# Modulating x alone ahead of a retention layer, with the context's tiles and a copy moved beside the query projection

**Profiler page.** One profiled execution on the slowest core, in us unless ns is written; L12 is line 12 of the kernel. 1 busy time (PEld: TensorE's weight loads), 2 busy tenths in 40 slices (PEclk: granted clock), 3 DMA queues, 4 the chain that ended last, 5 costly groups with the idle time before them and its releaser, 6 DMA issues.

```text
span 2578.5 us, 39413 instructions
## 1 busy us (share of the span) xinstructions
PE 2436.4 (94%) x16664; PEld 2148.9 (83%) x16664; DVE 1457.6 (57%) x2496; ACT 1145.4 (44%) x2155; POOL 78.2 (3%) x56
## 2 busy tenths in 40 slices
PE   8997999999999997999998997999999999998999
PEld 8986888889999995989996755687787689998999
DVE  7766554465665565556646997533333533246665
ACT  6553222346565564546544253432232333345554
POOL 0012222000000000000000000000000000000000
PEclk9998999999999997999999998999999999999999
DMA  6322544535354541334442200222322232124443
GB/s 249 143 98 95 181 176 179 196 131 180 115 188 163 195 175 69 129 133 156 168 158 78 96 17 22 76 82 74 114 78 77 84 145 82 67 99 162 164 171 141
DMA packets 49312, 329.40 MB, mean 128 GB/s; under 512 B 5360, under 2 KB 6512, under 8 KB 15344
## 3 DMA queue, kind: packets, MB, share of 16 engines
q1 hardware_dynamic: 46944, 320.19, 34.5%
q10 hardware_dynamic: 2192, 6.69, 0.7%
HBM read 325.80 MB, written 1.05 MB: 127 GB/s over the span
## 4 chain that ended last, share of the span: by engine, by line
PE 85%; DVE 10%; ACT 3%; issue 1%; DMA 0%; SPq 0%; ACTq 0%; DVEq 0%
PE psum L367 66%; DVE conv L2340 3%; PE psum L1514 2%; PE psum L935 2%; PE psum L1165 2%; PE psum L1154 2%; PE psum L1162 2%; PE psum L2459 1%; PE psum L1505 1%; DVE piece_lo L355 1%; DVE rstd L1669 1%; ACT piece_hi L333 1%; PE psum L941 1%; PE psum L1761 1%; PE psum L2447 1%
## 5 line engine op out<-in xcount | busy, mean ns | idle before, releaser
L355 DVE TENSOR_TENSOR piece_lo<-ring,piece_hi 128x512 fp32r<-128x512 f32 (+1 forms) x1100 | 713.2, 652 | 793.3 <-ACT piece_hi L333 779.6
L333 ACT ACTIVATE piece_hi<-ring 128x512 fp32r<-128x512 f32 (+1 forms) x1100 | 654.6, 599 | 933.7 <-PE psum L367 923.9
L367 PE MATMUL psum<-modulated_hi,piece_hi 128*128 128x512 f32 (+1 forms) x1152 | 398.7, 346 | 16.0 <-DVE modulated_lo L1715 8.9
L367 PE MATMUL psum<-x_hi,piece_hi 128*128 128x256 f32 x1392 | 396.1, 285 | 7.5 <-DVE piece_lo L355 3.6
L367 PE MATMUL psum<-modulated_lo,piece_hi 128*128 128x512 f32 (+1 forms) x1152 | 394.4, 342 | 0.0
L367 PE MATMUL psum<-modulated_hi,piece_lo 128*128 128x512 f32 (+1 forms) x1152 | 394.1, 342 | 0.0
L367 PE MATMUL psum<-x_lo,piece_hi 128*128 128x256 f32 x1392 | 393.1, 282 | 0.0
L367 PE MATMUL psum<-x_hi,piece_lo 128*128 128x256 f32 x1392 | 392.8, 282 | 0.0
L367 PEld LDWEIGHTS psum<-x_hi,piece_hi 128*128 128x128 f32 x1392 | 265.8, 191 | 11.9 <-issue 5.5
L367 PEld LDWEIGHTS psum<-x_lo,piece_hi 128*128 128x128 f32 x1392 | 265.7, 191 | 0.7 <-issue 0.5
L367 PEld LDWEIGHTS psum<-x_hi,piece_lo 128*128 128x128 f32 x1392 | 265.7, 191 | 0.0
(11 more groups left out here) (399 smaller groups left out, 3822.9 us busy)
## 6 DMA issues: line engine op xcount, KB each, us to landing
ring<-in_w_ada SPq DMA_DIRECT2D x48, 1024.0 KB, 4.8
ring<-in_w SPq DMA_DIRECT2D x44, 1024.0 KB, 4.8
ring<-in_gu SPq DMA_DIRECT2D x44, 1024.0 KB, 4.8
ring<-in_w_ret SPq DMA_DIRECT2D x24, 1024.0 KB, 4.8
ring<-in_w_in SPq DMA_DIRECT2D x23, 1024.0 KB, 4.8
ring<-in_w SPq DMA_DIRECT2D x32, 704.0 KB, 4.0
ring<-in_down SPq DMA_DIRECT2D x32, 704.0 KB, 4.1
ring<-in_w_kv SPq DMA_DIRECT2D x16, 1024.0 KB, 4.8
```

The costliest lines, as they stand in the source:

```text
L333: act.activation(k.piece_hi[p % PIECES][:, 0:hi - lo], k.ring[s % RING][:, lo:hi], ACT.Copy).then_inc(*m.up("piece_hi"))
L355: dve.tensor_tensor(k.piece_lo[p % PIECES][:, 0:hi - lo], k.ring[s % RING][:, lo:hi], k.piece_hi[p % PIECES][:, 0:hi - lo].bitcast(F32), A ...
L367: ins = pe.matmul(out, l, r, start=start and q == 0, stop=stop and q == 2)
```

**Timings so far.**

- time, median of 3 (lowest to highest): 2582.54 us (2581.53 to 2582.72)
- the profiled execution: 2580.07 us, span 2578.5 us
- busy share PE / PEld / DVE / ACT: 94% / 83% / 57% / 44%
- mean granted TensorE clock: 0.975
- chain that ended last, by engine: PE 85%, DVE 10%, ACT 3%

**Computes.**

```python
hx = modulate(x, norm_mix[i], sh_m, sc_m)
hc = modulate(h_ctx, norm_mix[i], csh_m, csc_m)
# retention_mixer
def project(h, rope):
    q, k, v, g = jnp.split(h @ w_in, [H * dk, 2 * H * dk, 2 * H * dk + H * dv], axis=-1)
...
qc, kc, vc, gc = project(hc, False)
qx, kx, vx, gx = project(hx, True)
...
sc_f = retention_state(kc, vc, lg_f, False)
```

**Modification.**

`NormByStream` treats x's columns of the 8 tiles first (`act`, `dve`), with a reciprocal over 256 columns. The context's reciprocal, its tiles and the copy of x are handed out one step after each piece of the queries' slabs (`act_context`, `dve_context`, `dve_copy`). The queries wait for x's tiles; the keys get a wait of their own on the context's tiles, by which their first slab is taken tile by tile.

```diff
--- before.py
+++ after.py
@@ -1716,6 +1716,76 @@
         ins.then_inc(*m.up("norm_dve", f"{self.name}.lo{t}"))
 
 
+class NormByStream(Norm):
+
+
+    def __init__(self, *args, **more):
+        super().__init__(*args, **more)
+        self.ready_both = [f"{self.name}.lo_c{t}" for t in range(DT)]
+
+    def label(self, what, t, s):
+        return f"{self.name}.{what}{'' if s else '_c'}{t}"
+
+    def act(self):
+        k, act = self.k, self.k.act
+        act.activation(k.eps[:, 3:4], k.eps[:, 2:3], ACT.Sqrt)
+        self.act_square(len(self.units) - 1)
+        self.act_root()
+        for t in range(DT):
+            self.high_of(t, 1)
+
+    def dve(self):
+        self.inverse_of(1)
+        for t in range(DT):
+            self.scale_of(t, 1)
+            if t:
+                self.low_of(t - 1, 1)
+        self.low_of(DT - 1, 1)
+
+    def act_context(self):
+        for _ in range(3):
+            yield
+        for t in range(DT):
+            self.high_of(t, 0)
+            yield
+
+    def dve_context(self):
+        self.inverse_of(0)
+        yield
+        for n in range(DT + 4):
+            if n < DT:
+                self.scale_of(n, 0)
+            if n >= 4:
+                self.low_of(n - 4, 0)
+            yield
+
+    def inverse_of(self, s):
+        k = self.k
+        k.dve.wait_ge(*k.m.at(f"{self.name}.std"))
+        w = k.rstd[:, s * T:s * T + T]
+        k.dve.reciprocal(w, w).then_inc(*k.m.up("norm_dve", f"{self.name}.inverse{s}"))
+
+    def scale_of(self, t, s):
+        k, dve, c = self.k, self.k.dve, self.part(t, s)
+        dve.wait_ge(*k.m.at(f"{self.name}.inverse{s}"))
+        if not s:
+            dve.wait_ge(*k.m.at(self.label("hi", t, 1)))
+        dve.scalar_tensor_tensor(self.slot(t, T), self.src(t)[:, c], self.gain(t, s), k.rstd[:, c], ALU.mult,
+                                 ALU.mult).then_inc(*k.m.up("norm_dve", self.label("n", t, s)))
+
+    def high_of(self, t, s):
+        k, act = self.k, self.k.act
+        act.wait_ge(*k.m.at(self.label("n", t, s)))
+        act.activation(at(self.split.hi, t, self.n)[:, self.part(t, s)], self.slot(t, T), ACT.Identity,
+                       bias=self.shift(t, s)).then_inc(*k.m.up("norm_act", self.label("hi", t, s)))
+
+    def low_of(self, t, s):
+        k, dve, c = self.k, self.k.dve, self.part(t, s)
+        dve.wait_ge(*k.m.at(self.label("hi", t, s)))
+        dve.scalar_tensor_tensor(at(self.split.lo, t, self.n)[:, c], self.slot(t, T), self.shift(t, s), at(self.split.hi, t, self.n)[:, c].bitcast(F32),
+                                 ALU.add, ALU.subtract).then_inc(*k.m.up("norm_dve", self.label("lo", t, s)))
+
+
 def of_tiles(a, n):
 
     return lambda t: a[:, t * n:(t + 1) * n] if isinstance(t, int) else a[:, t.start * n:t.stop * n]
@@ -2148,13 +2218,13 @@
         k.dve.tensor_tensor(self.Mx.lo[:, :], self.Kall[:, :], self.Mx.hi[:, :].bitcast(F32), ALU.subtract).then_inc(*m.up("mem_dve", "mem.lo"))
 
 
-def modulation(k, name, src, split, ns, layer, gain, part, source=None, **more):
+def modulation(k, name, src, split, ns, layer, gain, part, source=None, kind=Norm, **more):
 
     i = 2 * layer + (gain == "norm_ffn")
     gm = k.gains[:, 16 * i:16 * i + 16]
     col = (lambda t, s: 2 * t + s) if ns == 2 else (lambda t, s: 2 * t + 1)
     of = of_tiles(src, ns * T)
-    return Norm(k, name, ns * T, EPS6, split, of, lambda t, s: gm[:, col(t, s):col(t, s) + 1], lambda t, s: mod(k, layer, part, col(t, s), 1),
+    return kind(k, name, ns * T, EPS6, split, of, lambda t, s: gm[:, col(t, s):col(t, s) + 1], lambda t, s: mod(k, layer, part, col(t, s), 1),
                 streams=ns, source=source, **{"squared": lambda ts: tiles(of(ts), ns * T), **more})
 
 
@@ -2387,10 +2457,10 @@
         behind = k.top
         self.out_hi, self.out_lo = k.place("out_hi", 16 * T, gates_at, F32R), k.place("out_lo", 4 * 2048, values_at, F32R)
         k.top = behind
-        self.mod = modulation(k, "rt.in", R, self.hm, 2, 1, "norm_mix", 0, source=source)
+        self.mod = modulation(k, "rt.in", R, self.hm, 2, 1, "norm_mix", 0, source=source, kind=NormByStream)
         x, both = feature(self.hm, 2 * T, T, T), feature(self.hm, 2 * T)
         self.LQ = Linear(k, "rt.q", M_RQ, x, T, ready=self.mod.ready, freed=["dn01.done"])
-        self.LK = Linear(k, "rt.k", M_RK, both, 2 * T, freed=["rt.q.out3"])
+        self.LK = Linear(k, "rt.k", M_RK, both, 2 * T, ready=self.mod.ready_both, freed=["rt.q.out3"])
         self.LV = Linear(k, "rt.v", M_RV, both, 2 * T, kind="tokens", freed=["rt.k.out3"])
         self.LG = Linear(k, "rt.g", M_RG, x, T, freed=["rt.v.out7"], depth=3)
         self.dist, self.rope = R[:, 0:12 * T], R[:, 12 * T:16 * T]
@@ -2477,8 +2547,8 @@
 
         def take_q(r, res):
             act.activation(at(self.QX, r, 512), res, ACT.Copy).then_inc(*m.up("out_act", f"rt.q.out{r}"))
-        act_linear(k, self.LQ, take_q)
-        act.wait_ge(*m.at("rt.x"))
+        act_linear(k, self.LQ, take_q, self.mod.act_context())
+        after(k, act, "rt.x", self.mod.ready_both[-1])
         act.dma_start(self.rope, k.dram["rope"]).then_inc(*m.up("load_rope", "load.rope", 16))
         act.dma_start(self.dist, k.dram["dist"]).then_inc(*m.up("load_dist", "load.dist", 16))
         for slot, (L, j) in enumerate(self.linears):
@@ -2507,7 +2577,7 @@
             act.activation(self.w_[2], self.w_[1], ACT.Ln).then_inc(*m.up("ret_act", "rt.ln"))
         if slot in (7, 9, 11, 13):
             h = (slot - 7) // 2
-            after(k, act, *([f"rt.sw{h - 1}"] if h else ["load.dist", "rt.lg", "rt.turned_k1", f"rt.in.lo{DT - 1}"]))
+            after(k, act, *([f"rt.sw{h - 1}"] if h else ["load.dist", "rt.lg", "rt.turned_k1", self.mod.ready_both[-1]]))
             act.activation(self.WF, self.dist[:, 0:4 * T], ACT.Exp, scale=self.lg[:, h:h + 1]).then_inc(*m.up("ret_act", f"rt.wf{h}"))
             yield
             act.activation(self.WB, self.dist[:, 4 * T:8 * T], ACT.Exp, scale=self.lg[:, 4 + h:5 + h]).then_inc(*m.up("ret_act", f"rt.wb{h}"))
@@ -2549,9 +2619,12 @@
         k, m, dve = self.k, self.k.m, self.k.dve
         self.mod.dve()
         dve_rest(k, self.LQ.first)
-        x_of_both = self.R[:, :].rearrange("p (t s n) -> p t s n", s=2, n=T)[:, :, 1, :]
-        dve.tensor_copy(tiles(k.X[:, :], T), x_of_both).then_inc(*m.up("ret_dve", "rt.x"))
-        dve_linear(k, self.LQ)
+        ops = in_row(self.mod.dve_context(), self.dve_copy())
+        for j in range(self.LQ.m.slabs):
+            for part in range(PARTS):
+                dve_piece(k, PARTS * ahead(k, self.LQ.first + j) + part)
+                next(ops, None)
+        in_turn(ops)
         for slot, (L, j) in enumerate(self.linears):
             dve_slot(k, L, j, self.dve_beside(slot))
         self.dve_low(0)
@@ -2561,6 +2634,12 @@
         self.dve_low(2)
         self.dve_low(3)
         self.out.dve()
+
+    def dve_copy(self):
+        k = self.k
+        x_of_both = self.R[:, :].rearrange("p (t s n) -> p t s n", s=2, n=T)[:, :, 1, :]
+        k.dve.tensor_copy(tiles(k.X[:, :], T), x_of_both).then_inc(*k.m.up("ret_dve", "rt.x"))
+        yield
 
     def dve_beside(self, slot):
         k, m, dve = self.k, self.k.m, self.k.dve
```

**Outcome.** The kernel needs nearly the same time, 0.47% less.

| | before | after |
|---|---|---|
| time, median of 5 (lowest to highest) | 2582.54 us (2581.48 to 2587.27) | 2570.98 us (2569.52 to 2574.01) |
| the profiled execution, span | 2580.07 us, 2578.5 us | 2569.67 us, 2568.1 us |
| mean granted TensorE clock | 0.975 | 0.978 |

The ratio is 0.9953, with a 95% interval of 0.9941 to 0.9965. The prediction was 2575.0 us, within 2573.2 to 2577.6.

What follows compares the result with a forecast made beforehand. VectorE's chain before the queries' second slab was taken as the bound; halving it gains 8.0 us at full clock, 6.9 us with a halved clock. Forecast 2575.0 us, 7.5 us less, within 2573.2 to 2577.6 us.

Steps and rivals of the forecast that it cites:

- The first residual piece: Queries' second slab: ready 8.84 us after the reciprocal starts, as before the second feed-forward; from 2040.77 us that gives 2049.6 us.
- The end of the first slab: Queries' first slab: six products at 0.12 us behind the last of eight tiles, ending near 2050.3 us at full clock.
- The stall of the second piece: Queries' second slab: context's reciprocal (1.75 us) delays the second piece to 2052.6 us, TensorE wants it at 2051.7; 0.9 us.
- The front's forecast of 8.0 us at full clock: Front of the retention: the queries' second slab starts in effect at 2051.2 us instead of 2059.26, 8.0 us earlier.
- The clock in front: Queries' first slab: if still halved for some 3.5 us, it ends near 2052.4 us, the stall vanishes, 6.9 us are left.
- Beside the slabs: Queries' slabs: VectorE needs at most 0.62 + 0.79 us per piece, TensorE 1.41, about 3 us slack; x's copy hides.
- Nothing later changes, and the shift reaches the end: Everything behind the queries' slabs: no further gain or loss, so the front's gain carries whole to the kernel's end.

**Why the prediction missed by 4 us.**

**What the gain is.** The change made the kernel 11.6 us faster by the medians (2582.54 to 2570.98 us), where 7.5 us had been forecast. The main cause is that VectorE's work on the context (a reciprocal of 1.75 us and 16 tile operations at 0.40 us), and the copy of x (1.22 us), no longer stand between x's tiles and the residual pieces (`piece_lo`) of the queries' second slab. This gains 8.36 us from the square root in front of the retention to TensorE's wait of 2.0 us for the third head's weighted scores, in two profiles of each kernel within 0.03 us. With that work put back in front of the second slab, x's tiles still first, nothing of the time is left: 2582.26 us, ratio 0.9995 (0.9986 to 1.0004). The second slab then started 19.9 us behind the square root, and 19.2 us in the kernel before. So the order alone brings the second slab no earlier; the work beside the slabs does.

**The first residual piece: right.** The forecast took the distance from the reciprocal to the second slab's first residual piece (8.84 us) from a norm of the same shape later in the same trace. It was 2049.35 - 2040.56 = 8.79 us. The end of the first slab was forecast as six products behind VectorE's last tile. In fact TensorE set the pace there: its 48 products ran without a gap, one every 0.12 us, from the end of the warm-up products near 2044.9 us, and ended near 2050.4 us.

**The stall of the second piece: over-sized.** The context's reciprocal (1.75 us) was expected to hold TensorE for 0.9 us in front of the second slab's second piece. It did stand there, and the gap was about 0.5 us: the product before started at 2051.68 and the one behind at 2052.30 us, where neighbours are 0.12 us apart. Two small differences, both counted from the square root, closed on each other: the first slab ended 0.3 us later than forecast (near 2050.4 us, eleven starts of 0.12 us before 2051.68) and the second piece was ready 0.15 us sooner (2051.62 + 0.63 = 2052.25 us). The front's forecast of 8.0 us at full clock was thus 0.36 us short.

**The clock in front: an allowance too much.** 0.5 us had been taken off for a halved clock, since the kernel before showed 0.56 there. In the kernel after it was 1.00. No row showed how long such a halved stretch would last (the working had some 3.5 us), and none came. TensorE's warm-up products last until x's first tile is there, so the idleness of 1.88 us before the first product is gone. Before, the halved clock in front cost nothing, as VectorE set the pace of one tile in 1.58 us and TensorE needed less.

**Beside the slabs: right.** The context's tiles were forecast to hide behind the residual pieces. Twelve pieces of VectorE with a tile operation or two behind each kept ahead of TensorE, which did not wait between the second slab's second piece and the last product of the queries. The wait in front of the keys was 1.25 us, and 1.30 us in the kernel before, and the keys' start moved by 8.56 us, 0.20 of it from ahead of the square root.

**"Nothing later changes, and the shift reaches the end": the step that failed.** In the profiles another 1.7 us were gained between the wait for the third head and the end of a wait of 5.2 us in front of the read-out. The work and the waits there are the same in both kernels (for the third head 1.99 and 1.98 us of wait, and 32 products behind it in 8.86 and 7.17 us), but in the kernel before the clock was halved behind the wait for a time worth 1.7 us, and in the kernel after it was not. The stretch takes 71.8 us without such a fall and 73.5 us with one. Three findings show that this is clock and not work: warm-up products in the waits for the third and the fourth head make it 71.85 us in both kernels, which then lie 8.35 us apart at its end; a plain delay of 8.5 us of TensorE behind the changed queries brings the halved stretch back (73.53 us); and the unchanged kernel, profiled again, had full clock behind the first wait and lost the 1.7 us behind the second. The Trainium skill, in "TensorE: Matmul & The Clock Gate", section "What's actually happening", states that the window in which the chip looks at TensorE's activity is free-running and does not start anew with a kernel. The two profiles of the kernel before, with 0.78 behind the same wait of 1.99 us in one and 1.00 in the other, fit that, but they do not test it.

**The rest of the 11.6 us.** The profiled executions are 10.4 us apart: 0.20 ahead of the retention, 8.36 in its front, 1.69 up to the read-out, 0.14 behind it. The medians were 11.6 us apart in the first timing and 9.4 us in the second (2582.86 and 2573.42 us), where the prediction's range would have held the time. The 61 timed executions of the kernel before lay between 2579.6 and 2588.9 us, and its two profiles differ by 5.7 us, of which 4.4 arise ahead of the retention, in code that the change does not touch. The range of 4.4 us was thus too narrow for a kernel in which one more halved stretch behind a wait is worth 1.7 us and such stretches move by themselves. The forecast allowed for the clock only against the gain, 0.5 us in front, and for none of the later waits in its favour.

**What stays open.** How far the 1.7 us were luck. The times say that it was not all luck: over the two timings of both kernels, the means are 2582.99 us (20 executions) and 2571.99 us (10), 11.0 us apart, with a rough 95% interval of 9.6 to 12.4, and the front with the 0.20 us ahead of it is 8.56. With the two waits filled in both kernels the means are 7.3 us apart (11 and 5 executions, 5.1 to 9.5), which holds the front alone. So on average the change gained some microseconds of clock behind the front, but why the falls should be rarer there is not shown. The three profiles with a wait for the third head at 214.3 to 214.5 us and no fill lost 1.7 us there or at the next wait (3 of 3), those at 205.9, 210.0 and 216.9 us did not (0 of 4), but two of these, with 4.1 us of delay put behind the queries and with the context put back in front, had twice the halved clock behind the wait in front of the read-out (0.72 against 0.86 over 12 us). That fits a dependence on the place in time, but it is too few, and the second profile of the kernel before moved its fall from one wait to the other.

**What to carry to other kernels.**

Work that only a later consumer needs should leave the chain in front of the next weights' pieces, not only be put behind the urgent part: putting x first gained nothing while the context's tiles still stood ahead of the next slab, and 8.4 us once they were handed out one step per piece. A place where the same code already runs in the new form (here a norm over one stream elsewhere in the trace) gives its times closely: here 8.84 us stood for 8.79. But ask of each stretch which engine will set its pace once the other has less to do. The clock can add to a gain, as here, and the halved stretches of an unchanged kernel moved from one execution to the next: list the waits of TensorE behind the change, price each halved stretch by the rows, and give the range both signs of it.

**What the runs showed of the hardware.**

- A wait of TensorE of 2.0 us was in one profile followed by a halved clock, worth 1.7 us, and in another not, in the same kernel. One of 1.98 us was twice followed by full clock in the changed kernel.
- Two executions of the same program had different granted clocks in stretches such as 504 to 512 us (1.00 and 0.79) and came to the same instruction 4.4 us apart.
- Warm-up products in two waits of 2.0 and 2.7 us took 1.7 us off the stretch behind them in the kernel before, and nothing in the kernel after, where the clock had not fallen. Both kernels so filled had twice as much halved clock at the next wait of 5.2 us (0.72 against 0.86 over 12 us), but so had two kernels without such products.
- After 9.2 us without products the clock was 0.50 when they set in again. With x's tiles first and the context's tiles still in front, the wait for the third head ended 2.6 us later than in the kernel before, 0.7 of it from the later start of the second slab.
- VectorE's float32 reciprocal took 3.35 us for 128x512 and 1.75 us for 128x256.
